# Conditioning chunks among the gate chunks, and the sample's key and value sums on VectorE, in a hybrid decoder layer

## The chip, the cores and the metric

The kernel runs on all 8 cores of one Trainium2 chip. Its time is the device time of the slowest core, in microseconds. PE is TensorE, ACT is ScalarE, DVE is VectorE, POOL is GpSimd, SP is SyncE, whose queue issues the weight transfers.

## What is computed

One layer of a conditioned decoder, for a prompt of 512 rows and 8 samples of one row, D = 2048, f32. Core c gives 64 prompt rows and sample c. Shortened:

```python
mod = silu(c) @ w_ada + b_ada                      # 6 x 2048, per group
h = rms_norm(x, g0) * (1 + mod[1]) + mod[0]
q, k, v, p, gb, gc, hc, gl = split(h @ w_in)       # q, k, v 768 wide, p, gb, gc, hc 512, gl 3 x 2048
br_a = ((pool(p) @ w_pool_grp) * pool_scale) @ w_pool_br
br_b = (gb * causal_conv3(gc * hc)) @ w_conv_br
br_c = dilated_window_attention(q, k, v, bias) @ w_attn_br
x = x + mod[2] * rms_norm((sigmoid(gl[0])*br_a + sigmoid(gl[1])*br_b + sigmoid(gl[2])*br_c) @ w_o, g1)
h2 = rms_norm(x, g2) * (1 + mod[4]) + mod[3]
u = causal_conv3(h2 @ w_up)
x = x + mod[5] * rms_norm((gelu(u_gate) * u_val) @ w_down, g3)
```

The new keys and values of prompt and sample are outputs too.

## The kernel before, in words

**The stream.** Every core reads all weights, cut by `lay_out_weights` into 672 chunks of 128 x 1024 f32 (512 KB), in the order that `schedule()` writes out by hand. SP issues chunk n into buffer n mod 11 of `raw` once PE has used chunk n - 11 (`w_used`). The order: 20 conditioning units ("ada", 8 chunks each), among which the 8 chunks each of "va" (values of head groups 1 and 2), "k" (their keys, two units of 4) and "kv0" (keys and values of group 0) stand at the places that `VA_BEFORE`, `K_BEFORE` and `KV0_BEFORE` give in numbers of conditioning chunks; then q (12 chunks), p, c, h, b (8 each), 12 gate units of 8, the branches (20), ada 20, w_o, ada 21 to 23, w_up, w_down.

**What a chunk costs.** A conditioning chunk goes to PE as it is, in f32: 2 matmuls of 512 columns into column groups of one bank (L581). Of every other chunk ACT makes `whi`, a copy in f32r (L1158, `HI` = 6 buffers), DVE makes `wlo` = raw - whi over the raw chunk (L1477), and PE multiplies by three products, hi x hi, lo x hi, hi x lo (L398 to L400): 6 matmuls for most chunks (97 rows: 81 of the prompt, the sample's at 96), 24 for a va or k chunk (512 rows), 12 for kv0. For va and k the sample's row goes extra, as two columns `hs` (high and low part of `xs_h`) with the chunk's hi and lo: L616 and L617, 32 matmuls of 512 columns in all, L600 and L601, 64 of 256 columns, into bank T. Their two rows are copied to `ksr` and `vsr` and added in `turn_q` (L457 to L463) by a product with `ones2`.

**Steps.** All other work hangs on the stream: `after(n, step)` places a step in an engine's program at chunk n, on PE before the chunk's matmuls, on ACT and DVE behind the chunk's whi or wlo. Each engine runs its program in order, so a step that waits holds back the chunks behind it. Of each conditioning unit u: ACT copies the bank (`mod_copy`, at 4 chunks behind the unit), PE sums the column groups and adds the bias row that a GpSimd transfer brings (`modulation`, at 7, 4 for the first two units), DVE takes it (`mod_out_`, at 8). Units 0 to 7 make scale and shift of h. At `QUARTER[i]` DVE and ACT build a quarter of h (`modulate`, `h_scale`, `h_high`, `h_low`).

**Front.** DVE's memsets, with relb's last, release GpSimd (`set_up`), which issues relb, onehot, xM and xW; `bias_rows` (PE, chunks 7 to 9) makes the relative-bias rows, `bias_out` (ACT) copies them, `squares`, `square_sums` and `sums` (chunks 8 to 13) give the norms.

**Attention.** After kv0 and modulation 19 GpSimd issues the 16 bias transfers, k_cache, v_cache and counts. `turned_q` (DVE) places q and the sample's new key; head h runs at `HEAD[h]`: `scores` (PE), `softmax` (DVE, +4), `exp` (ACT, +8), `turn_probs`, `probs`, `values`. `turn_rows` (PE, G0 + 8), GpSimd's pooling and convolution, `group`, `pooled` and `conv` stand between the gate chunks; G0 is the first gate chunk, Q0 the last of q.

Of the kernel before, what the change touches and what calls it, by code (L numbers as in the profile page):

```python
# [62 lines left out]
HI = 6  # L63

ADA_COL = (0, 4, 1, 5, 2, 6, 3, 7, *range(8, 24))
VA_BEFORE = (30, 38, 47, 54, 63, 70, 80, 87)
K_BEFORE = (94, 101, 107, 113, 119, 125, 131, 137)
KV0_BEFORE = (145, 147, 149, 151, 153, 155, 157, 159)


def schedule():
# [13 lines left out]
    for u in range(12):  # L85
        s += unit("gate", u)
# [136 lines left out]
def layer(nc, a, out):  # L223
# [9 lines left out]
    def region(start, end, *items):  # L233
        o, made = start, []
        for name, shape, dt in items:
# [55 lines left out]
    MS0 = at["top"]  # L291
    mod_sum = [place(f"mod_sum{i}", [P, 512]) for i in range(2)]
    vnew, = region(MS0, at["top"], ("vnew", [1, AW], F32))
# [3 lines left out]
    ksc = place("ksc", [P, NPAIR])  # L297
    q_p, q_s = place("q_p", [P, NPAIR, NR]), place("q_s", [P, NPAIR, NR])
    KM0 = at["top"]
# [3 lines left out]
    ones, relb, csig, ones2 = region(early, at["top"], ("ones", [P, P], F32), ("relb", [33, G * HG], F32), ("csig", [P, KD, 2], F32),  # L303
                                     ("ones2", [2, 1], F32))
# [5 lines left out]
    ksr, vsr = region(B0, at["top"], ("ksr", [2, AW], F32), ("vsr", [2, AW], F32))  # L310
# [8 lines left out]
    MOD = (M, S[2])  # L319
# [13 lines left out]
    hs_pre, hs_hi, hs_lo, sq_sum, smp_set, ks_zero = named("hs_pre", "hs_hi", "hs_lo", "sq_sum", "smp_set", "ks_zero")  # L333
# [3 lines left out]
    k_out, va_out, vs_row, vs_out = named("k_out", "va_out", "vs_row", "vs_out")  # L337
# [32 lines left out]
    def bank_of(kind, u):  # L370

        if kind == "ada":
            return MOD[u % 2]
# [7 lines left out]
    def tensor_program(pe):  # L381
# [30 lines left out]
        def sums(i):  # L412

            if i == 0:
                claim(S[0], "ssq")
                claim(S[1], "ssq")
                pe.wait_ge(set_up, 1)
# [32 lines left out]
        def turn_q():  # L450
# [3 lines left out]

            claim(B, "ks")
            for i in range(NPAIR):
                t = pe.matmul(B.ap[:, i:i + 1], ksr[:, i * P:(i + 1) * P], ones2, start=True, stop=True)  # L457
            signal(B, "ks", t)
            pe.wait_ge(vs_row, 2)
            claim(S[0], "vs0")  # L460
            signal(S[0], "vs0", pe.matmul(S[0].ap[0:1, 0:256], ones2, vsr[:, 0:256], start=True, stop=True))
            claim(S[1], "vs1")
            signal(S[1], "vs1", pe.matmul(S[1].ap[0:1, :], ones2, vsr[:, 256:AW], start=True, stop=True))  # L463
# [48 lines left out]
        def values(h):  # L512
            pe.wait_ge(pt_act, h + 1)
            pe.wait_ge(pt_dve, h + 1)
            if h == 0:
                pe.wait_ge(vs_in, 16)
# [1036 lines left out]
```

## Time and profile before

| | us |
|---|---|
| median of 3 runs | 1170.72 (1168.83 to 1171.61) |
| the profiled execution | 1173.66 |
| its span, slowest core (7) | 1171.9 |
| spans of the 8 cores | 1151.9 to 1171.9 |
| busy of core 7: PE, DVE, ACT, POOL | 1037.7, 743.5, 634.9, 153.1 |
| read from HBM | 364.62 MB, 312 GB/s over the span |

The profiled execution is longer than its span by what lies around the instructions of a core. "Busy" is the time in which an engine has an instruction in work. A matmul's record is longer than its distance to the next one, as they are pipelined: costs are taken from distances. The clock column of a stretch is the granted share of 2.4 GHz.

### The profile page before, as it was taken

The numbers are of one execution on the slowest core, as the hardware profiler recorded it, in microseconds if no ns is written. First come the engines' busy times: TensorE is split into PE (matmuls) and PEld (weight loads), VectorE is DVE, ScalarE is ACT, GpSimd is POOL, SyncE is SP. The second block draws the span as 40 slices with busy tenths as digits, with TensorE's granted clock in tenths as the row PEclk, the third lists the DMA queues.
The fourth block names the chain that finished last, engine by engine and source line by source line (L and its number), as shares of the span: only waits on it lengthen the run. The fifth ranks groups of instructions, "written<-read, shape, count | busy, mean of one in ns | idle before, by whom it ended". The sixth has DMA issues, their size and how long they took to land.

```text
span 1171.9 us, 12897 instructions; the slowest of 8 cores (1151.9 to 1171.9 us)
## 1 busy us (share of the span) xinstructions
PE 1037.7 (89%) x4654; PEld 623.3 (53%) x4654; DVE 743.5 (63%) x849; ACT 634.9 (54%) x785; POOL 153.1 (13%) x203
## 2 busy tenths in 40 slices
PE   3979998899997899999997987988898989999997
PEld 0224544545455576766754641556565656666554
DVE  0232352111254687877768862788889988998776
ACT  0422212111254677866764761677777777776764
POOL 3000040000003027000104002011211121210000
PEclk7689899999999899999999999999999999999999
DMA  8989999999999999999999999999999999999994
GB/s 275 312 263 330 327 320 328 311 334 325 324 333 258 324 296 324 308 276 315 286 327 323 337 319 334 325 324 327 321 327 319 323 327 320 324 330 326 326 333 156
DMA packets 103457, 366.73 MB, mean 313 GB/s; under 512 B 14923, under 2 KB 14939, under 8 KB 102456
## 3 DMA queue, kind: packets, MB, share of 16 engines
q1 hardware_dynamic: 97232, 352.91, 92.8%
q0 software_dynamic: 6160, 13.00, 4.2%
q8 instruction: 37, 0.61, 0.2%
q14 instruction: 26, 0.21, 0.1%
q10 hardware_dynamic: 2, 0.01, 0.0%
HBM read 364.62 MB, written 1.24 MB: 312 GB/s over the span
## 4 chain that ended last, share of the span: by engine, by line
DMA 40%; PE 39%; DVE 11%; ACT 5%; issue 3%; POOL 1%; SPq 0%; DVEq 0%; ACTq 0%
DMA raw<-in_weights 40%; DVE wlo L1477 8%; PE Y L398 8%; PE Y L400 7%; PE Y L399 7%; ACT whi L1158 4%; PE M L581 2%; DVE t L1419 2%; PE S L581 1%; PE S L502 1%; PE Y L409 1%; PE S L398 1%; PE S L399 1%; PE S L400 1%; ACT t L1090 1%
## 5 line engine op out<-in xcount | busy, mean ns | idle before, releaser
L1477 DVE TENSOR_TENSOR wlo<-raw,whi 128x1024 fp32r<-128x1024 f32 x480 | 589.8, 1258 | 255.3 <-ACT whi L1158 243.8
L1158 ACT CAST whi<-raw 128x1024 fp32r<-128x1024 f32 x480 | 500.0, 1051 | 330.0 <-DMA raw<-in_weights 289.7
L398 PE MATMUL Y<-whi,hMh 128*97 128x512 f32 x672 | 275.7, 410 | 47.0 <-DVE wlo L1477 46.6
L400 PE MATMUL Y<-wlo,hMh 128*97 128x512 f32 x672 | 267.9, 399 | 0.0
L399 PE MATMUL Y<-whi,hMl 128*97 128x512 f32 x672 | 267.2, 398 | 0.0
L398 PEld LDWEIGHTS Y<-whi,hMh 128*97 128x97 f32 x672 | 110.7, 165 | 119.6 <-DVE wlo L1477 78.4
L400 PEld LDWEIGHTS Y<-wlo,hMh 128*97 128x97 f32 x672 | 110.6, 165 | 47.3
L399 PEld LDWEIGHTS Y<-whi,hMl 128*97 128x97 f32 x672 | 110.8, 165 | 40.1 <-issue 0.5
L581 PE MATMUL M<-raw,cZ 128*32 128x512 f32 x384 | 70.7, 632 | 23.4 <-DMA raw<-in_weights 23.3
L581 PE MATMUL S<-raw,cZ 128*32 128x512 f32 x384 | 76.8, 623 | 12.0 <-DMA raw<-in_weights 11.9
L581 PEld LDWEIGHTS M<-raw,cZ 128*32 128x32 f32 x384 | 12.9, 111 | 63.7 <-DMA raw<-in_weights 39.6
L692 POOL DMA_DIRECT2D mod_sum<-in_b_ada x24 | 11.9, 495 | 254.8 <-PE B L440 147.7
L581 PEld LDWEIGHTS S<-raw,cZ 128*32 128x32 f32 x384 | 13.1, 110 | 56.4 <-DMA raw<-in_weights 34.1
L398 PE MATMUL Y<-whi,hWh 128*128 128x512 f32 x64 | 28.6, 448 | 15.0 <-DVE wlo L1477 15.0
L398 PE MATMUL Y<-whi,fH 128*97 128x512 f32 x88 | 35.9, 408 | 4.6 <-DVE wlo L1477 4.4
L400 PE MATMUL Y<-wlo,fH 128*97 128x512 f32 x88 | 34.7, 394 | 0.0
L399 PE MATMUL Y<-whi,fL 128*97 128x512 f32 x88 | 34.6, 393 | 0.0
L1419 DVE SCALAR_TENSOR_TENSOR t<-S,ffn_w,t 128x95 f32<-128x95 f32 x136 | 33.4, 308 | 0.6
L1199 DVE TENSOR_TENSOR sqW<-sqW 128x1024 f32<-128x1024 f32 x4 | 4.9, 1224 | 45.5 <-ACT sqW L888 45.5
L903 ACT COPY mod_sum<-S 98x512 f32<-98x512 f32 x12 | 7.0, 583 | 46.7 <-PE M L581 24.6
L903 ACT COPY mod_sum<-M 98x512 f32<-98x512 f32 x12 | 7.0, 580 | 43.4 <-PE S L581 24.1
L849 POOL DMA_DIRECT2D up_sb<-in_st_ffn x22 | 11.6, 527 | 142.4 <-ACTq L1076 142.4
(344 smaller groups left out, 1190.8 us busy)
## 6 DMA issues: line engine op xcount, KB each, us to landing
raw<-in_weights SPq DMA_DIRECT2D x672, 512.0 KB, 12.2
xW<-in_xW POOLq DMA_DIRECT2D x4, 1024.0 KB, 23.9
gate<-in_norm_g POOLq DMA_DIRECT2D x2, 776.0 KB, 13.4
bias<-d_bias POOLq DMA_DIRECT2D x4, 384.0 KB, 14.3
xM<-in_xM POOLq DMA_DIRECT2D x1, 776.0 KB, 13.4
scale<-in_norm_g POOLq DMA_DIRECT2D x1, 776.0 KB, 11.1
x<-in_xN POOLq DMA_DIRECT2D x1, 776.0 KB, 10.3
out_y<-mg SPq DMA_DIRECT2D x4, 128.0 KB, 2.3
```

Source lines behind the costliest of these rows:

```text
L398: pe.matmul(dst, xh, hi, start=first, stop=False, skip_group_check=True)
L399: pe.matmul(dst, xl, hi, start=False, stop=False, skip_group_check=True)
L400: return pe.matmul(dst, xh, lo, start=False, stop=last, skip_group_check=True)
L409: signal(bank, f"bias{g}", pe.matmul(bank.ap[0:HG, 0:n1 - n0], relb[:, g * HG:(g + 1) * HG], onehot[:, g, n0:n1], start=True, stop=True))
L502: pe.matmul(dst, q_p[rows, i, :], kT[rows, i, 0:w], start=True, stop=False, skip_group_check=True)
L581: t = pe.matmul(MOD[u % 2].ap[group, :], cZ[:, k, :], part(raw[n % RAW], i, 512), start=k < 4, stop=k >= KD - 4, tile_position=(0, k % 4 * ...
L692: gp.dma_start(mod_sum[u % 2][MB:MB + 1, :], a["b_ada"][:, ADA_COL[u] * 512:(ADA_COL[u] + 1) * 512]).then_inc(mod_bias[u % 2], 16)
L903: act.copy(mod_sum[u % 2][0:MB, :], MOD[u % 2].ap[0:MB, :]).then_inc(mod_row, 1)
L1090: act.mul(tt[u % 4][:, c, 2:NR], src[:, c, 2:NR], ffn_w[:, 2, w:w + 1]).then_inc(tap_out, 1)
L1158: act.copy(whi[m % HI], raw[n % RAW]).then_inc(w_hi, 1)
L1419: step(dve.scalar_tensor_tensor(out=t[:, c, 2:NR], in0=src[:, c, 2 - d:NR - d], scalar=ffn_w[:, i, w:w + 1], in1=t[:, c, 2:NR], op0=ALU.mu ...
L1477: dve.tensor_tensor(wlo[n % RAW], raw[n % RAW], whi[m % HI], ALU.subtract).then_inc(w_lo, 1)
```

## The change

- Conditioning units 16 to 19 leave the early stretch and stand before gate units 0, 3, 6 and 9; their banks are M alone. The early stretch has 128 conditioning chunks in place of 160, and the va, k and kv0 chunks stand closer.
- L600, L601, L616 and L617 go. DVE multiplies each raw va or k chunk by the sample's `xs_h` and adds up in `acc_v` and `acc_k` (`sample_products`), before it makes wlo; PE sums over the partitions with `ones` at the end of va, k 0 and k 1 (`sample_value_sum`, `sample_key_sum`).
- `bias_rows` moves to chunks 3 to 5, `bias_out` to 4 to 6; relb's memset comes first and releases GpSimd; the memsets of `q_p` and `q_s` pass to GpSimd, after the last use of acc_k.
- k_cache comes padded, as one contiguous row a partition, and `turned_q` waits for it. `HI` is 5. `HEAD`, `turn_rows` and the steps behind it take new places. GpSimd issues bias rows 16 and 17 behind the memsets of PTp and PTs, 18 and 19 behind the convolution, and no longer waits for modulation 19 before the bias transfers.

The core of the diff:

```diff
-HI = 6
+HI = 5
-VA_BEFORE = (30, 38, 47, 54, 63, 70, 80, 87)
-K_BEFORE = (94, 101, 107, 113, 119, 125, 131, 137)
-KV0_BEFORE = (145, 147, 149, 151, 153, 155, 157, 159)
+VA_BEFORE = (26, 32, 42, 47, 58, 63, 74, 79)
+K_BEFORE = (84, 89, 93, 98, 102, 107, 111, 115)
+KV0_BEFORE = (117, 118, 120, 121, 123, 124, 126, 127)
...
-    for n in range(160):
+    for n in range(128):
...
-    for u in range(12):
-        s += unit("gate", u)
+    for i in range(4):
+        s += unit("ada", 16 + i)
+        for u in range(3 * i, 3 * i + 3):
+            s += unit("gate", u)
...
-    MOD = (M, S[2])
+    MOD = [M if 16 <= u < 20 else (M, S[2])[u % 2] for u in range(24)]
...
-    HEAD = (Q0 + 17, G0 + 19, G0 + 44, G0 + 68)
+    HEAD = (Q0 + 17, G0 + 10, G0 + 42, G0 + 74)
-    QUARTER = [LAST["ada", 2 * i + 1] + (9 if i else 6) for i in range(4)]
+    QUARTER = [LAST["ada", 2 * i + 1] + 6 for i in range(4)]
...
+        def sample_value_sum():
+            pe.wait_ge(acc_step, 16)
+            claim(T, "sv")
+            for i in range(2):
+                t = pe.matmul(T.ap[0:1, :], ones[:, 0:1], acc_v[:, i, :], start=i == 0, stop=i == 1)
+            signal(T, "sv", t)
+        def sample_key_sum(u):
+            pe.wait_ge(acc_step, 32 + 16 * u)
+            claim(T, f"sk{u}")
+            for pair in range(2):
+                for i in range(4):
+                    t = pe.matmul(T.ap[:, pair:pair + 1], acc_k[:, i, pair * P:(pair + 1) * P], ones[:, 0:1], start=i == 0, stop=i == 3,
+                                  skip_group_check=True)
+            signal(T, f"sk{u}", t)
...
-            after(7 + g, bias_rows, g)
+            after(3 + g, bias_rows, g)
...
-            after(LAST["ada", u] + (4 if u < 2 else 7), modulation, u)
+            after(LAST["ada", u] + (4 if u < 8 else 7), modulation, u)
+        after(LAST["va", 0] + 3, sample_value_sum)
+            after(LAST["k", u] + 3, sample_key_sum, u)
...
-        after(G0 + 8, turn_rows)
-        after(G0 + 22, group)
+        after(G0 + 2, turn_rows)
+        after(G0 + 17, group)
...
-            after(LAST["ada", u] + (2 if u < 2 else 4), mod_copy, u)
+            after(LAST["ada", u] + (2 if u < 8 else 4), mod_copy, u)
...
-        after(G0 + 12, turned_rows)
-        after(G0 + 25, conv)
+        after(G0 + 6, turned_rows)
+        after(G0 + 20, conv)
...
+        gp.wait_ge(acc_used, 3)
+        gp.memset(q_p, 0.0).then_inc(q_zero, 1)
+        gp.memset(q_s, 0.0).then_inc(q_zero, 1)
         gp.wait_ge(w_used, KV_END + 1)
-        gp.wait_ge(B.full, B.filled("mod19"))
...
+        def sample_products(n, kind, u, q):
+            dve.wait_ge(raw_in[n % RAW], 16 * (n // RAW + 1))
+            acc, per, width, done = (acc_v, 2, 512, 0) if kind == "va" else (acc_k, 4, 256, 16 + 16 * u)
+            dve.wait_ge(acc_step, done + per * q)
+            if q == 0 and kind == "k":
+                dve.wait_ge(T.full, T.filled(f"sk{u - 1}" if u else "sv"))
+            for i in range(per):
+                k = per * q + i
+                chunk, x = raw[n % RAW][:, i * width:(i + 1) * width], xs_h[:, k:k + 1]
+                if q == 0:
+                    dve.tensor_scalar(acc[:, i, :], chunk, x, None, ALU.mult).then_inc(acc_step, 1)
+                else:
+                    dve.scalar_tensor_tensor(out=acc[:, i, :], in0=chunk, scalar=x, in1=acc[:, i, :],
+                                             op0=ALU.mult, op1=ALU.add).then_inc(acc_step, 1)
...
+                if kind in ("va", "k"):
+                    sample_products(n, kind, u, q)
+                    dve.wait_ge(acc_step, 2 * (q + 1) if kind == "va" else 16 + 16 * u + 4 * (q + 1))
                 dve.wait_ge(w_hi, m + 1)
                 dve.tensor_tensor(wlo[n % RAW], raw[n % RAW], whi[m % HI], ALU.subtract).then_inc(w_lo, 1)
```

## Rows read from the trace of the kernel before

**Rows 1.** The profile page, part 4: the chain that ended last, shares by engine.

```profile
DMA 40%; PE 39%; DVE 11%; ACT 5%; issue 3%; POOL 1%; SPq 0%; DVEq 0%; ACTq 0%
```

**Rows 2.** Windows, core 7: stretch, length, busy us of each engine, clock, DMA, GB/s.

```profile
0.00:10.00 10.00, 2.75 (x8) 0.38 (x8) 2.16 (x10) 1.51 (x2) 6.75 (x16) 1.00 0.71 187
0.00:85.00 85.00, 57.37 (x202) 15.16 (x202) 20.58 (x34) 21.85 (x28) 11.24 (x25) 0.74 0.90 281
85.00:200.00 115.00, 101.11 (x495) 56.79 (x496) 39.04 (x53) 21.53 (x30) 15.24 (x17) 0.91 0.99 329
200.00:337.00 137.00, 124.92 (x660) 66.09 (x659) 28.30 (x28) 27.81 (x38) 3.88 (x8) 0.99 0.99 323
337.00:396.00 59.00, 45.79 (x210) 29.89 (x209) 32.38 (x34) 32.63 (x41) 13.39 (x23) 0.94 1.01 294
396.00:448.00 52.00, 52.00 (x246) 36.44 (x245) 41.37 (x40) 36.08 (x40) 8.03 (x14) 0.97 0.96 309
448.00:604.00 156.00, 153.07 (x715) 105.61 (x714) 119.22 (x115) 110.91 (x125) 24.95 (x27) 0.99 0.97 304
575.00:590.00 15.00, 15.00 (x68) 10.58 (x68) 7.64 (x7) 5.27 (x5) 4.24 (x9) 1.00 0.96 257
700.00:1147.00 447.00, 401.71 (x1707) 251.85 (x1707) 369.55 (x461) 316.34 (x411) 63.08 (x82) 1.00 1.00 326
```

**Rows 3.** Timeline of PE in the first 40 us: start, busy us, what, idle before.

```profile
16.70 1.92 PE L581 MATMUL M<-raw,cZ 128*32 128x512 f32 x4 [3.20 <-DMA raw<-in_weights]
...
32.39 3.57 PE L409 MATMUL Y<-onehot_s,relb 33*4 33x512 f32 x4
...
36.21 1.92 PE L581 MATMUL M<-raw,cZ 128*32 128x512 f32 x4
```

**Rows 4.** DMA issues: KB each, us from issue to landing.

```profile
onehot_s<-in_onehot POOLq DMA_DIRECT2D x1, 433.1 KB, 9.5
...
k_s<-in_k_cache POOLq DMA_DIRECT2D x1, 384.0 KB, 22.7
```

**Rows 5.** The sigmoid copies of the twelve gate units.

```profile
L1014 ACT ACTIVATE sg<-Y x12: 585/598/599, 448.5 to 603.9; 97x512 f32<-97x512 f32 x12
```

**Rows 6.** Timeline of PE: key chunk, modulation, four conditioning chunks.

```profile
231.39 0.28 PE L600 MATMUL T<-whi,hs 128*2 128x256 f32 x1
231.51 0.28 PE L601 MATMUL T<-wlo,hs 128*2 128x256 f32 x1
...
237.59 1.10 PE L440 MATMUL B<-mod_sum,sel_rows_s 99*97 99x512 f32 x2
...
247.54 1.92 PE L581 MATMUL M<-raw,cZ 128*32 128x512 f32 x16
```

**Rows 7.** Timeline of PE: six one-column products of the sample's keys.

```profile
379.72 1.49 PE L457 MATMUL B<-ones,ksr 2*128 2x1 f32 x12
```

**Rows 8.** Timeline of DVE: four products of 128x512 in the first quarter of h.

```profile
68.50 2.74 DVE L1245 SCALAR_TENSOR_TENSOR xW<-xW,coef,rsb 128x512 f32<-128x512 f32 x4
```

**Rows 9.** The profile page, part 5: the making of wlo.

```profile
L1477 DVE TENSOR_TENSOR wlo<-raw,whi 128x1024 fp32r<-128x1024 f32 x480 | 589.8, 1258 | 255.3 <-ACT whi L1158 243.8
```

**Rows 10.** Timeline of GpSimd: first and last step of pooling and convolution.

```profile
446.83 1.42 POOL L771 TENSOR_TENSOR sA<-pT 128x384 f32<-128x384 f32 x1 [15.34 <-issue]
...
468.41 1.00 POOL L809 TENSOR_TENSOR cv<-cv,gbT 128x388 f32<-128x388 f32 x1
```

**Rows 11.** Timeline of PE at the first kv0 chunk.

```profile
300.36 0.50 PE L398 MATMUL Y<-whi,hWh 128*128 128x512 f32 x1 [2.21 <-DVE wlo L1477]
300.70 0.40 PE L399 MATMUL Y<-whi,hWl 128*128 128x512 f32 x1
300.94 0.39 PE L400 MATMUL Y<-wlo,hWh 128*128 128x512 f32 x1
...
301.80 0.63 PE L400 MATMUL Y<-wlo,hWh 128*97 128x512 f32 x1
302.22 0.63 PE L398 MATMUL Y<-whi,hWh 128*128 128x512 f32 x1
```

More of the change, by code:

```diff
@@ L580, in tensor_program @@
                     group = slice(k % 4 * ML, (k % 4 + 1) * ML)
-                    t = pe.matmul(MOD[u % 2].ap[group, :], cZ[:, k, :], part(raw[n % RAW], i, 512), start=k < 4, stop=k >= KD - 4,
+                    t = pe.matmul(MOD[u].ap[group, :], cZ[:, k, :], part(raw[n % RAW], i, 512), start=k < 4, stop=k >= KD - 4,
                                   tile_position=(0, k % 4 * ML))
@@ L590, in tensor_program @@
                 if q == 0:
-                    for bank in (*K_BANK[u], T):
+                    for bank in K_BANK[u]:
                         claim(bank, f"k{u}")
@@ L723, in pool_program @@
         step.settle()
-        step(gp.memset(ksr[:, 0:256], 0.0))
-        step(gp.memset(vsr[:, 0:256], 0.0))
-        step.settle()
-        gp.sem_inc(ks_zero, 1)
-        for u in range(10, 20):
+        for u in range(10, 16):
             mod_bias_row(u)
+        gp.wait_ge(acc_used, 3)
+        gp.memset(q_p, 0.0).then_inc(q_zero, 1)
+        gp.memset(q_s, 0.0).then_inc(q_zero, 1)
         gp.wait_ge(w_used, KV_END + 1)
-        gp.wait_ge(B.full, B.filled("mod19"))
         gp.dma_start(kmask, a["kmask"]).then_inc(km_in, 16)
@@ L902, in mod_copy @@
                 act.wait_ge(B.full, B.filled(f"mod{u - 2}"))
-            act.copy(mod_sum[u % 2][0:MB, :], MOD[u % 2].ap[0:MB, :]).then_inc(mod_row, 1)
+            act.copy(mod_sum[u % 2][0:MB, :], MOD[u].ap[0:MB, :]).then_inc(mod_row, 1)
             act.wait_ge(mod_row, u + 1)
-            act.sem_inc(MOD[u % 2].free, 1)
+            act.sem_inc(MOD[u].free, 1)
         def h_high(k):
@@ L920, in keys @@
             unit_done("k", u)
-            step(act.copy(ksr[:, (2 + 2 * u) * P:(4 + 2 * u) * P], T.ap[0:2, 0:256]))
+            act.wait_ge(T.full, T.filled(f"sk{u}"))
+            step(act.copy(ksc[:, 2 + 2 * u:4 + 2 * u], T.ap[:, 0:2]))
             for pair, bank in enumerate(K_BANK[u]):
@@ L940, in keys_values0 @@
                 step(act.copy(vn[0:n, b, 0:256], Y[b].ap[0:n, 256:512]))
-            step(act.copy(ksr[0:1, 0:256], Y[1].ap[S0 - P:S0 - P + 1, 0:256]))
-            step(act.copy(vsr[0:1, 0:256], Y[1].ap[S0 - P:S0 - P + 1, 256:512]))
+            step(act.copy(ksr, Y[1].ap[S0 - P:S0 - P + 1, 0:256]))
+            step(act.copy(vnew[:, 0:256], Y[1].ap[S0 - P:S0 - P + 1, 256:512]))
             step.settle()
@@ L958, in values @@
             act.wait_ge(hm_pre, 1)
-            step(act.copy(vsr[:, 256:AW], T.ap[0:2, :]))
+            act.wait_ge(T.full, T.filled("sv"))
+            step(act.copy(vnew[:, 256:AW], T.ap[0:1, :]))
             for b in range(2):
@@ L966, in values @@
             act.sem_inc(va_out, 1)
+            act.sem_inc(acc_used, 1)
         def key_mask():
@@ L970, in key_mask @@
             act.copy(kmb, kmask).then_inc(km_set, 1)
-        def sample_value():
-            for i, cols in enumerate((slice(0, 256), slice(256, AW))):
-                act.wait_ge(S[i].full, S[i].filled(f"vs{i}"))
-                step(act.copy(vnew[:, cols], S[i].ap[0:1, 0:cols.stop - cols.start]))
-                step.settle()
-                act.sem_inc(S[i].free, 1)
-                act.sem_inc(vs_out, 1)
         def rows_out(kind):
@@ L1105, in scalar_program @@
         for g in range(G):
-            after(min(8 + g, 9), bias_out, g)
+            after(4 + g, bias_out, g)
         for i in range(4):
@@ L1178, in vector_program @@
         turned = lambda bank, n: bank.ap[:, 0:n * NR].rearrange("p (k t) -> p k t", t=NR)
+        dve.memset(relb, 1.0).then_inc(set_up, 1)
         dve.memset(ones, 1.0)
@@ L1185, in vector_program @@
         step(dve.memset(onesr[:, SMP:NR], 0.0))
-        dve.memset(ones2, 1.0)
-        dve.memset(q_p, 0.0)
-        step(dve.memset(q_s, 0.0))
         step.settle()
-        dve.memset(relb, 1.0).then_inc(set_up, 1)
+        dve.sem_inc(set_up, 1)
         dve.wait_ge(c_in, 16)
@@ L1437, in vector_program @@
         for u in range(24):
-            after(LAST["ada", u] + (5 if u < 2 else 8), mod_out_, u)
+            after(LAST["ada", u] + (5 if u < 8 else 8), mod_out_, u)
         for i in range(4):
@@ L1448, in vector_program @@
         after(Q0 + 13, turned_q)
-        after(G0 + 12, turned_u)
-        after(G0 + 28, pooled_low)
-        after(G0 + 26, conv_low)
+        after(G0 + 6, turned_u)
+        after(G0 + 23, pooled_low)
+        after(G0 + 21, conv_low)
         for h in range(HG):
```

71 lines of the change are left out of this document (36 added, 35 removed).

## The prediction

> **What bounds the kernel now.** I read the page's chain of waits first: transfers hold 40% of it, TensorE (PE) 39% [rows 1]. Two bounds share the span, so I cut it into stretches at the kernel's own stages and read, for each, the bytes a second beside PE's busy time [rows 2]. From 700 to 1147 us the weight stream is the bound: 326 GB/s, DMA engines full, PE busy 401.7 of 447. I take that as the rate of an undisturbed stream; a 512 KB chunk then costs 1.61 us. All cores read 672 chunks before and after, so a gain can only be a stretch in which the stream runs below 326 and no longer does. The deficits: 0 to 85 us at 281 GB/s, 85 x (1 - 281/326) = 11.7 us; 85 to 337 at 329 and 323, about nothing; 337 to 396 at 294, 5.8 us; 396 to 448 at 309, 2.7 us; 448 to 604 at 304, 10.5 us. In the last two PE is busy 52.0 of 52 and 153.1 of 156: there PE is the bound. From 200 to 337 it is busy 124.9 of 137, with 12.1 us idle.
>
> **Front.** The first 10 us run at 187 GB/s [rows 2], a start-up of 4.3 us that stays; 7.4 of the 11.7 us remain. Their cause: three bias pieces stand at chunks 7 to 9, on PE from 32.39 [rows 3], and with the sums of squares behind them PE then has no break before it has caught up. Slots come free late, and the stream starves behind it. The change puts them at chunks 3 to 5, where PE sits idle some 3 us before each chunk (3.20 us before the one at 16.70 [rows 3]). A piece costs 36.21 - 32.39 = 3.8 us, so three nearly fill three such gaps. They need onehot: the transfer takes 9.5 us [rows 4] and its issue comes earlier, since relb's memset now leads DVE's list and the q memsets have left it. Bounds: 0 (clock and squares hold the sums back) to 7.4; I take 7, as the gaps are about as long as the pieces.
>
> **Gate stage.** Twelve sigmoid copies from 448.5 to 603.9 [rows 5] span 11 units, 88 chunks, 1.77 us each against 1.61 for the transfer. Of the 10.5 us, 575 to 590 runs at 257 GB/s, 3.2 us: x and gain rows are fetched there with DMA engines at 0.96, and they still will be. So 2.7 + 10.5 - 3.2 = 10.0 us can be regained. The change puts 32 conditioning chunks among the 96 gate chunks. A conditioning chunk costs PE 1.92/4 = 0.48 us, its unit's modulation 1.10 us [rows 6]. PE then needs 96 x 153.1/88 + 32 x 0.48 + 4 x 1.1 = 187 us in a stretch whose transfers take 128 x 1.61 = 206. A ring of 11 chunks (17.7 us) evens out the attention steps, whose starts are now 32 chunks apart, one in each group of 24 gate and 8 conditioning chunks. Bounds: 0 to 10; I take 10, since 19 us of slack is nearly twice the present deficit.
>
> **Early stretch, where the price is.** Between the last value chunk and the end of kv0 there were 89 chunks (73 conditioning), now 65 (49); the 16 k and kv0 chunks stay. PE's 124.9 us [rows 2] lose 24 x 0.48 = 11.5, three modulations 3.3, and 64 sample matmuls on key chunks at 231.51 - 231.39 = 0.12 us [rows 6], 7.7. (The 32 on value chunks go too, in a stretch with slack.) They gain the sums over partitions: the value sum is two 512-wide f32 matmuls, each like a modulation, 2.2 us; a key sum has 8 one-column matmuls, and 6 such took 1.49 us [rows 7], so 2.0 us, twice. That makes 124.9 - 22.5 + 6.2 = 108.6 us of work. Transfers take 65 x 1.61 = 104.7. PE becomes the bound, even without a stall. Stalls: DVE now does two or four products on a chunk before it may overwrite raw with wlo. Four 128x512 products of this type took 2.74 us [rows 8], 0.69 each; one of 256 columns is bounded by 0.34 and 0.69, I take 0.4, as the width halves and a fixed part stays. So a key chunk costs DVE 1.6 us before the 1.26 us of wlo [rows 9], partly beside whi. Where ACT or DVE first waits for PE (a copy or a modulation), PE waits for that sum. I see four such places: k's first chunk (values waits for the value sum, then three copies, whi, wlo: about 2.5), after modulations 9 and 12 (1.5 and 2.3) and kv0's first chunk, since the sample columns are copied at the position of kv0's second chunk, behind the last key sum (2). That is 8 us in place of the 12.1, most of which was waiting for data. 108.6 + 8 - 104.7 = 12 us late. The ring holds 17.7 us, less the key chunk in hand (24 matmuls, 5.6) and about 4 for a transfer (estimates), so 8 are covered and **4 are lost**. Bounds: 0 (all stalls under the ring) to 12 (ring no help). I take 4.5.
>
> **The rest.** The q memsets pass to GpSimd, idle there; cover: its wait for the end of kv0; price without it 1 us. k_cache, now 128 long rows in place of 768 of 512 B, is 0.4 of 2.9 MB in the dip of 337 to 396: its share of 5.8 us is 0.8, so 0 to -0.8, taken 0. DVE now waits for it before the first scores, with wlo of the following chunks behind, PE behind those: issued 9 us after kv0's end and 22.7 us under way [rows 4], it lands at 32 us, while DVE gets there after 25 chunks, 40 us: 0, or 8 if the queue slips by 16. One whi buffer fewer: ACT waits for a used one only where PE is behind and sets the pace itself; 0 to +1.6 (one chunk's time), taken 0. Row transposes and GpSimd's pooling keep their distance: the chain runs 446.83 to 469.4 [rows 10], 22.6 us, and ACT's conv step follows turned_rows by 14 chunks, 22.5 us: 0 to +1. Modulation rows 16 to 19 are 2 KB transfers behind GpSimd's steps, 40 chunks ahead of need: 0. HEAD and the final stages are otherwise as before.
>
> **Sum** against the profiled execution's 1173.66 us (span 1171.9): -7 - 10 + 4.5 = -12.5, so 1161.2. The median of the runs, 1170.72, lies 2.9 below the profiled one: **1158.2**, said as 1158. About 0.2%, 2.3 us, can be told from no change.
>
> **Rivals.** *Ring takes it all*: the early stretch never starves; the granted clock there is 0.99 [rows 2] and the 12.1 us idle show room. Against: transfers plus ring are 4 us short. -17: 1153.5. Chance 0.18.
>
> *Clock falls between gates*: conditioning chunks leave PE waiting for data 0.48 in 1.61 us. At 300.36, after 2.21 us idle, matmuls came 0.42 us apart for some 3 us, 1.2 GHz in place of 2.4, against 0.24 just before [rows 11]; ten of them, 1.9 us. Four such falls and a granted share like the 0.91 of 85 to 200 us turn 187 us of PE work into 203 and leave no slack: +5, 1163. Against: 700 to 1147 has PE busy 0.90 at 1.00. Chance 0.11. The Trainium skill, TensorE: Matmul & The Clock Gate, section on HAM oscillation, says that an array which waits for a transfer between short groups of matmuls is set back to the slow clock each time. The row at 300 agrees, the stretch from 700 does not; by that rule alone the four places would cost 4 x 1.9 = 7.6 us.
>
> *Gate stage is bound by its own order* (softmax, exp, transposes), not by PE's load: then only the front gains, 1168.2 + 1 = 1169. For it: PE's fullness contains waits the records hide. Against: PE's records leave only 2.9 of the 156 us open. Chance 0.08.
>
> *Slower: the denser early stretch.* Each of 8 key chunks waits today's 0.76 us (12.1/16) plus 1.6 us of products, each kv0 chunk 0.76, and the sums' waits add 5: 30 us idle. PE then needs 138.6 against 104.7 + 8, 26 us lost, net +9: 1180. It decides once the idle time passes 104.7 + 8 + 17 - 108.6 = 21 us, 1.3 a chunk. Against: PE is late there, so wlo is mostly made before it comes. Chance 0.11.
>
> **Numbers.** Forecast 0.52, rivals 0.18, 0.11, 0.08, 0.11. Faster 0.81, same 0.08 (the third rival), slower 0.11. The range leaves out the slower case and a little below: from 1149, where the early loss is 0 and the slowest core gains its whole deficit with the packets, to 1170.
>
> **What would show it.** Front: L409 matmuls before 30 us, 0 to 85 us above 300 GB/s. Gates: PE busy under 0.95 and 320 GB/s or more with four conditioning units inside. Early: from the first key chunk to kv0's end PE busy over 0.9, the GB/s below 320 at its end, idle before wlo-released matmuls near 8 us. It is wrong if the gate stretch stays at 304 GB/s, or if the early stretch takes over 130 us for its 65 chunks.

## The result, and the profile after

The changed kernel takes **1197.0 us** (median of 9 runs), the kernel before, on the same chip, 1171.5: a ratio of 1.0223, 95% interval 1.0206 to 1.0241. It is 2.2% slower, where a gain of 1.1% was forecast. In some runs the cores of a die have a lower granted clock and the time is some per cent longer; ratios and intervals, here and below, leave those runs out. The kernel's profiled execution, on core 7, again the slowest:

```profile
0.00:85.00 85.00, 64.27 (x236) 20.75 (x237) 23.79 (x37) 23.70 (x30) 11.43 (x25) 0.94 0.96 308
85.00:160.00 75.00, 60.81 (x325) 35.25 (x326) 26.03 (x45) 12.32 (x19) 5.12 (x7) 0.89 0.98 317
160.00:175.00 15.00, 1.61 (x6) 0.83 (x3) 13.94 (x12) 6.68 (x8) 8.31 (x6) 0.68 0.99 334
175.00:200.00 25.00, 21.87 (x93) 12.45 (x91) 7.54 (x11) 1.78 (x4) 0.55 (x1) 0.85 0.54 163
200.00:305.00 105.00, 94.63 (x442) 57.65 (x443) 31.43 (x47) 20.14 (x28) 3.54 (x7) 0.93 0.84 259
405.00:631.00 226.00, 206.74 (x979) 132.57 (x978) 141.52 (x136) 129.23 (x144) 32.06 (x42) 0.94 0.99 317
700.00:1170.00 470.00, 424.58 (x1810) 265.67 (x1808) 387.01 (x479) 333.77 (x432) 63.10 (x82) 1.00 1.00 327
```

These are windows of the changed kernel; the columns are those of [rows 2]. The first 85 us run at 308 GB/s in place of 281, and the stretch of the gates, 405 to 631 us here, at 317 in place of 304: both are faster, as was aimed at. The last row is as before. The loss stands between: from 160 to 175 us PE does 1.6 us of work, from 175 to 200 the stream moves 163 GB/s, and from 200 to 305, while the keys and kv0 are computed, 259. Before, 85 to 337 us ran at 323 to 329.

The page of the changed kernel says the same in its chain, where [rows 1] had transfers ahead of PE; VectorE now holds 14%, and h's products on line 1254 appear with 1%:

```profile
PE 44%; DMA 34%; DVE 14%; ACT 4%; issue 2%; POOL 1%; SPq 0%; DVEq 0%; ACTq 0%
DMA raw<-in_weights 34%; PE Y L401 9%; DVE wlo L1509 9%; PE Y L402 8%; PE Y L403 8%; ACT whi L1169 3%; PE S L602 2%; DVE t L1432 2%; PE M L602 2%; DVE xW L1254 1%; PE B L443 1%; PE S L519 1%; PE Y L618 1%; PE S L618 1%; ACT t L1102 1%
```

**A ledger of the loss.** A chunk is issued when the chunk 11 places ahead of it in the stream has been used and its buffer is free. So the issue of the chunk 11 behind a stage's last one tells when that stage was through. Medians over the eight cores, in us, counted from the weight transfers in the traces of before and after; the third line adds the prediction's own terms to the first (a chunk moved out of a stage is 1.61 us):

```
                      last value chunk   last kv0 chunk   last gate chunk   last chunk
before                     199.7             336.7            597.1          1141.9
after                      196.1             320.0            618.7          1162.9
before, as forecast        179.8             282.7            584.6
after minus forecast       +16.3             +37.3            +34.1
```

The forecast of 179.8 is 199.7 - 7 (front) - 8 x 1.61; of 282.7, 137.0 us more less 24 x 1.61 and plus the 4.5 of the early stretch; of 584.6, 260.4 more plus 32 x 1.61 less the 10 of the gates. The term of the gates came, and went past its bound of 10: -13.2 was measured where -10 stood. All of the error is ahead of them: 16.3 us by the last value chunk, where the prediction had "a stretch with slack", and another 21.0 us in the stretch of keys and kv0, on top of the 4.5 that it had lost there.

**The stop at 160 us.** The timeline of DVE and of GpSimd in the changed kernel, around the last quarter of h:

```profile
157.87 10.80 DVE L1254 SCALAR_TENSOR_TENSOR xW<-xW,coef,rsb 128x512 f32<-128x512 f32 x4
168.59 0.15 DVE L1261 TENSOR_TENSOR hs<-xs_h,hs 128x4 fp32r<-128x4 f32 x1
168.66 2.73 DVE L1263 SCALAR_TENSOR_TENSOR hWl<-xW,modc,hWh 128x512 fp32r<-128x512 f32 x4
171.31 1.40 DVE L1499 SCALAR_TENSOR_TENSOR acc_v<-raw,xs_h,acc_v 128x512 f32<-128x512 f32 x2
172.75 1.23 DVE L1509 TENSOR_TENSOR wlo<-raw,whi 128x1024 fp32r<-128x1024 f32 x1
```

```profile
157.86 3.21 POOL L727 TENSOR_TENSOR xM<-xM,rsb 128x1552 f32<-128x1552 f32 x1 [0.35 <-DVEq L1251]
161.15 3.12 POOL L729 TENSOR_TENSOR xM<-xM,coef 128x1552 f32<-128x1552 f32 x1
164.34 3.11 POOL L731 TENSOR_TENSOR xM<-xM,modc 128x1552 f32<-128x1552 f32 x1
```

and of PE, at value chunk q 6, at k's first chunk, after modulations 9 and 12, and at kv0's first chunk:

```profile
174.03 0.79 PE L401 MATMUL Y<-whi,hWh 128*128 128x512 f32 x1 [13.39 <-DVE wlo L1509]
...
203.28 0.79 PE L618 MATMUL Y<-hWh,whi 128*128 128x512 f32 x1 [3.73 <-DVE wlo L1509]
...
216.34 0.67 PE L618 MATMUL Y<-hWh,whi 128*128 128x512 f32 x1 [2.07 <-DVE wlo L1509]
...
266.27 0.50 PE L618 MATMUL S<-hWh,whi 128*128 128x512 f32 x1 [2.94 <-DVE wlo L1509]
...
286.97 0.47 PE L401 MATMUL Y<-whi,hWh 128*128 128x512 f32 x1 [2.08 <-ACT hWl L951]
```

The four products of h, 2.74 us in the first quarter [rows 8], take 10.80 here: GpSimd, released by the same coefficients, starts on its half of the last quarter (the rows of xM) 0.01 us ahead. ScalarE reads each product as it is ready:

```profile
161.66 0.72 ACT L930 ACTIVATE hWh<-xW,modc 128x512 fp32r<-128x512 f32 x1 [3.71 <-DVE xW L1254]
164.85 0.72 ACT L930 ACTIVATE hWh<-xW,modc 128x512 fp32r<-128x512 f32 x1 [2.47 <-DVE xW L1254]
168.04 1.38 ACT L930 ACTIVATE hWh<-xW,modc 128x512 fp32r<-128x512 f32 x2 [2.47 <-DVE xW L1254]
```

So a product of DVE ends some 0.6 us after one of GpSimd's has ended, at 161.07, 164.27 and 167.45. The Trainium skill, SBUF — State Buffer, section Who interferes with whom, says that a VectorE instruction with two inputs in SBUF contends with a GpSimd instruction that reads SBUF, and that the one issued second is blocked until the first ends; the four rows agree with it. Behind the products stand hWl, the value sums and wlo of value chunk q 6, and PE waits 13.39 us for that wlo. It then works at the 1.2 GHz level of its clock until 178.9 (matmuls 0.43 us apart, then 0.23).

The collision was there before:

```profile
160.86 10.84 DVE L1245 SCALAR_TENSOR_TENSOR xW<-xW,coef,rsb 128x512 f32<-128x512 f32 x4
```

```profile
160.85 3.24 POOL L711 TENSOR_TENSOR xM<-xM,rsb 128x1552 f32<-128x1552 f32 x1 [0.35 <-DVEq L1242]
```

But value chunk q 6 stood 9 chunks behind the place of the last quarter; the change has the quarters and the chunks moved by different amounts, and it stands 5 behind. PE had work for the time then (it waited 1.8 us before modulation 7 and 2.6 before value chunk q 6), and has none now. For the second and third quarter, whose products take 2.74 us in both kernels, the distance fell from 8 to 6 and 5 too, and PE waits longer there as well. After:

```profile
106.39 0.79 PE L401 MATMUL Y<-whi,hWh 128*128 128x512 f32 x1 [6.32 <-DVE wlo L1509]
...
135.86 0.80 PE L401 MATMUL Y<-whi,hWh 128*128 128x512 f32 x1 [4.21 <-DVE wlo L1509]
```

Before:

```profile
117.80 0.80 PE L398 MATMUL Y<-whi,hWh 128*128 128x512 f32 x1 [1.90 <-DVE wlo L1477]
...
146.89 0.50 PE L398 MATMUL Y<-whi,hWh 128*128 128x512 f32 x1 [2.33 <-DVE wlo L1477]
...
178.00 0.50 PE L398 MATMUL Y<-whi,hWh 128*128 128x512 f32 x1 [2.59 <-DVE wlo L1477]
```

Together these three waits are 23.9 us on core 7 in place of 6.8, 17.1 more: about the 16.3 of the ledger.

**The four stalls that were named** are the last four rows of PE under "The stop at 160 us": 10.8 us in all, forecast 8. DVE's products for the sample's sums are near the forecast too: means of 0.75 us on 512 columns (0.69) and 0.48 on 256 (0.4).

### The profile page after: what moved, and what is told of

Read it like the earlier page. It is cut to its first block, busy times and chain, and to the rows that moved or that the text cites. A ratio compares the mean times of both kernels' runs of the same rounds, so it can differ in the third digit from the quotient of the medians.

```text
span 1194.7 us, 12832 instructions; the slowest of 8 cores (1174.9 to 1194.7 us)
## 1 busy us (share of the span) xinstructions
PE 1039.0 (87%) x4582; PEld 630.3 (53%) x4582; DVE 765.7 (64%) x895; ACT 635.6 (53%) x783; POOL 151.5 (13%) x203
## 4 chain that ended last, share of the span: by engine, by line
PE 44%; DMA 34%; DVE 14%; ACT 4%; issue 2%; POOL 1%; SPq 0%; DVEq 0%; ACTq 0%
DMA raw<-in_weights 34%; PE Y L401 9%; DVE wlo L1509 9%; PE Y L402 8%; PE Y L403 8%; ACT whi L1169 3%; PE S L602 2%; DVE t L1432 2%; PE M L602 2%; DVE xW L1254 1%; PE B L443 1%; PE S L519 1%; PE Y L618 1%; PE S L618 1%; ACT t L1102 1%
## 5 line engine op out<-in xcount | busy, mean ns | idle before, releaser
L1169 ACT CAST whi<-raw 128x1024 fp32r<-128x1024 f32 x480 | 501.7, 1051 | 319.2 <-DMA raw<-in_weights 282.7
L401 PE MATMUL Y<-whi,hMh 128*97 128x512 f32 x672 | 281.3, 419 | 58.1 <-DVE wlo L1509 57.9
L402 PE MATMUL Y<-whi,hMl 128*97 128x512 f32 x672 | 271.0, 403 | 0.0
L602 PE MATMUL M<-raw,cZ 128*32 128x512 f32 x448 | 83.5, 638 | 16.6 <-DMA raw<-in_weights 16.6
L602 PE MATMUL S<-raw,cZ 128*32 128x512 f32 x320 | 65.0, 624 | 12.0 <-DMA raw<-in_weights 11.8
L401 PEld LDWEIGHTS Y<-whi,hWh 128*128 128x128 f32 x64 | 13.1, 205 | 48.5 <-DVE wlo L1509 38.7
L602 PEld LDWEIGHTS S<-raw,cZ 128*32 128x32 f32 x320 | 10.6, 109 | 49.0 <-DMA raw<-in_weights 31.7
## 6 DMA issues: line engine op xcount, KB each, us to landing
gate<-in_norm_g POOLq DMA_DIRECT2D x2, 776.0 KB, 13.2
```

What stands on the lines that cost most here:

```text
L401: pe.matmul(dst, xh, hi, start=first, stop=False, skip_group_check=True)
L402: pe.matmul(dst, xl, hi, start=False, stop=False, skip_group_check=True)
L602: t = pe.matmul(MOD[u].ap[group, :], cZ[:, k, :], part(raw[n % RAW], i, 512), start=k < 4, stop=k >= KD - 4, tile_position=(0, k % 4 * ML))
L1169: act.copy(whi[m % HI], raw[n % RAW]).then_inc(w_hi, 1)
```

## The experiments

Kernels were tried on several chips, which differ by 1% in the time of the kernel before. Ratios are always to the kernel before on the same chip, and stage times are compared only between kernels of one chip. "Theory A" in the first expectations is the collision of GpSimd and DVE at the last quarter of h.

### One part at a time

The front alone (bias rows at chunks 3 to 5 and relb's memset first):

```
-            after(7 + g, bias_rows, g)
+            after(3 + g, bias_rows, g)
...
```

> The kernel before with only the front part of the change: bias rows at chunks 3 to 5, relb's memset first. Both theories: 7 us less than before, about 1164, ratio 0.994. If it is over 1170, the front part was never worth what its stretch (0 to 85 us) shows.

Only two of its runs count, 1155.7 and 1160.1 us, beside 1163.1 for the kernel before: too few for a ratio, and taken up again below.

Everything but the four moved units (the stream's order, distances and bank use of before; sums on DVE, front, padded cache, five buffers):

> The changed kernel without the move: 160 conditioning chunks early, the old places of va, k, kv0, quarters and heads; DVE makes the sample's sums, the front part and the padded key cache stay. Theory A (the loss is the value chunks that stand too close behind the last quarter of h, which DVE makes slowly while GpSimd works on xM): about 1163, near front_only. Theory C (DVE's products delay each chunk's wlo and cost by themselves): over 1175, 10 us or more above front_only.

1168.9 us, ratio 1.0052 (1.0016 to 1.0089): between the two theories' figures, 1163 and over 1175. The loss of 2.2% comes with the moved order, or with the order and the rest together; the rest alone brings no gain either.

Everything but the sums on DVE (they go back to TensorE):

> The changed kernel, but the sample's keys and values stay matmuls on PE, as before. Theory A: the hole before the seventh value chunk stays, PE has some 14 us more work in a stretch where it is late: 1200 to 1208. Theory C (DVE's products are the loss): below 1185.

1188.4 us, ratio 1.0221 (1.0149 to 1.0293). The changed kernel was not run on this chip; at its ratio of 1.0223 it would take 1189 us here (an estimate), so theory A's 3 to 11 us more did not come, nor theory C's 12 or more less. The interval is wide; what the traces of this group say of the sums comes below.

The changed kernel with GpSimd's products behind the wlo of value chunk q 6:

```
         gp.wait_ge(coef_done, 4)
+        gp.wait_ge(w_lo, 7)
```

> The changed kernel; GpSimd begins its three products on xM only when wlo of the seventh value chunk is made, so they no longer run beside DVE's last four h products. Theory A: those take 0.7 us each, not 2.7, PE's idle time before the seventh value chunk falls from 13 to 5 or 6 us, the total falls by 8 to 10 us, to 1187 to 1189. Theory B (PE is overloaded in the early stretch whatever the stalls): the hole shrinks, the total stays within 3 us of 1197, as the backlog behind it sets the time.

Ratio 1.0137 (1.0037 to 1.0238), from two runs, 1183.8 and 1173.7 us. The trace of this kernel shows the mechanism undone. DVE, PE and GpSimd:

```profile
156.76 2.74 DVE L1255 SCALAR_TENSOR_TENSOR xW<-xW,coef,rsb 128x512 f32<-128x512 f32 x4
```

```profile
164.86 0.80 PE L401 MATMUL Y<-whi,hWh 128*128 128x512 f32 x1 [4.42 <-DVE wlo L1510]
```

```profile
164.96 3.20 POOL L728 TENSOR_TENSOR xM<-xM,rsb 128x1552 f32<-128x1552 f32 x1 [8.55 <-DVE wlo L1510]
168.24 2.79 POOL L730 TENSOR_TENSOR xM<-xM,coef 128x1552 f32<-128x1552 f32 x1
171.11 2.79 POOL L732 TENSOR_TENSOR xM<-xM,modc 128x1552 f32<-128x1552 f32 x1
```

10.80 us became 2.74 and PE's wait of 13.39 us became 4.42. The same instruction, the same tiles, the same place: only GpSimd's work stands elsewhere. That the collision makes two thirds of the stop is shown: 9 us of the 13.4 went. Chunk 92 was issued at 172.6, beside 180.8 in the kernel of this chip that has the collision and its sums on TensorE. That the whole kernel is faster for it is likely and not shown, as the interval of the ratio holds the changed kernel's 1.022.

### Distances, sums and a buffer, on one chip

Value chunks back to 8 or 9 chunks behind their quarters, GpSimd as in the changed kernel:

```
-VA_BEFORE = (26, 32, 42, 47, 58, 63, 74, 79)
-K_BEFORE = (84, 89, 93, 98, 102, 107, 111, 115)
+VA_BEFORE = (29, 36, 45, 51, 61, 67, 77, 83)
+K_BEFORE = (87, 91, 95, 99, 103, 107, 111, 115)
```

> The changed kernel once more, as the measure for the other three on this chip. All theories: 1.020 to 1.025 of the kernel before (1187 to 1192 us where the kernel before takes 1163).

> The changed kernel with the value chunks each 3 to 4 chunks later (and the key chunks before 107 up to 3 later), so that the first value chunk that needs a quarter of h stands 8 to 9 chunks behind the quarter's place, as before the change, and not 5 or 6. GpSimd's products stay where they were. Theory A (the distance between a quarter of h and its value chunk is what the schedule lost: TensorE's waits for whi/wlo of value chunks were 6.3, 4.2 and 13.4 us on core 7 after the change, 1.9, 2.3 and 1.8 before): the three waits fall below 3 us each, chunk 92 is issued 10 to 16 us earlier than in the changed kernel, and the time is 10 to 16 us shorter (ratio to before 1.008 to 1.013). Theory B (the early stretch is short of VectorE time and of clock whatever the places): chunk 92 up to 4 us earlier, time within 5 us of the changed kernel. Theory C (only the collision with GpSimd counts): between, 8 to 10 us, as with GpSimd's products later, and the waits of 6.3 and 4.2 us stay.

> The same with the sample's keys and values summed on TensorE as before the change (front, order of the stream, padded cache and five high-half buffers as in the changed kernel). Theory V (sums on VectorE cost about 10 us by their waits and products, beside what the places cost): another 8 to 12 us shorter than with the later value chunks alone, ratio to before 0.998 to 1.003. Rival W (the 12 us that sums on TensorE gave at chunk 152 were the same stalls seen twice): within 4 us of the kernel with later value chunks alone. If the order of the stream gives what was forecast once its stalls are gone, this kernel is at 0.990.

> The kernel before with the front part of the change and with five buffers for the high halves of the weights in place of six, nothing else. Theory V (sums on VectorE account for the 1.005 of the kernel that has all but the moved units): five buffers cost nothing, ratio to before 0.993 to 0.997, and the issue of chunk 671 comes as in the kernel with the front part alone. Rival H (TensorE's input runs out sooner with five buffers, all along the kernel, and that is most of the 10 us): ratio 1.001 or more.

Measured: the changed kernel 1.0215 (1.0195 to 1.0236); with later value chunks 1.0222 (1.0159 to 1.0286); with these and the sums on TensorE 1.0107 (1.0064 to 1.0150); before with front and five buffers 1.0009 (0.9984 to 1.0033), between theory V and rival H. The 1.008 to 1.013 of theory A did not come, nor the 0.998 to 1.003 of theory V, though the last step has V's size. Issue times, medians over cores (and the spread over cores at the end of kv0):

```
                       chunk 92  behind last value  behind last kv0  behind last gate
changed kernel          182.1         195.0         319.0 (313-321)       620.3
later value chunks      166.5         189.3         309.3 (303-329)       613.4
and sums on TensorE     166.3         188.0         299.4 (296-301)       604.4
```

The later value chunks shorten the three waits of core 7 to 2.9, 3.3 and 4.6 us. The 15.6 us by chunk 92 are those that theory A named, but they flatter: at that point the changed kernel has used seven value chunks, this one six. Where both have used all eight and no key chunk (the issue of chunk 101, 198.6 and 189.3 us), 9.3 are left. The median core keeps them to the end of kv0 (9.7), has 6.9 of them behind the last gate chunk and 4.8 at chunk 671, and yet the time is not better. The slowest cores, 0 and 1, are later than any of the changed kernel already at the end of kv0 (329 and 327). Windows of 200 to 300 us, later value chunks, core 0 and core 2:

```profile
200.00:300.00 100.00, 91.39 (x374) 57.58 (x374) 28.00 (x45) 15.41 (x23) 3.05 (x6) 0.75 0.74 219
...
200.00:300.00 100.00, 90.45 (x431) 54.94 (x429) 33.27 (x46) 22.19 (x29) 3.05 (x6) 0.95 0.82 263
```

The same with the sums on TensorE, core 0:

```profile
200.00:300.00 100.00, 96.40 (x480) 55.25 (x479) 24.98 (x23) 25.40 (x37) 5.81 (x12) 1.00 0.89 289
```

and the kernel before with the front alone, core 0:

```profile
200.00:300.00 100.00, 97.92 (x476) 53.65 (x477) 14.41 (x15) 15.71 (x24) 2.92 (x6) 0.81 0.96 305
```

Two things must be kept apart here. Cores 0 and 1 (0.75 and 0.77) have matmuls 0.26 us apart where the others have 0.23, a granted clock of 0.81 before any wait is added. That falls on pairs of cores in other kernels of this study too, with the sums on TensorE as well: the row of the front alone shows it. It says nothing of the sums. On the other six cores of the kernel with later value chunks the clock is 0.91 to 0.97 and PE idles 9.6 us of the 100; with the sums on TensorE it is 1.00 on all eight and PE idles 3.6. From chunk 101 to the end of kv0 these six cores take 118 to 122 us, and all eight cores 111.4 with the sums on TensorE, which has the products with the sample's column to do besides. Cores 0 and 1 take 137 and 135.

What a stall does to the clock is seen in PE's timeline of the kernel with later value chunks on core 0, behind modulation 9:

```profile
221.40 0.55 PE L618 MATMUL Y<-hWh,whi 128*128 128x512 f32 x1 [2.74 <-DVE wlo L1509]
...
222.31 0.49 PE L618 MATMUL Y<-hWh,whi 128*128 128x512 f32 x1
222.59 0.63 PE L619 MATMUL Y<-hWl,whi 128*128 128x512 f32 x1
223.02 0.63 PE L620 MATMUL Y<-hWh,wlo 128*128 128x512 f32 x1
```

Soon after 2.74 us idle, from 222.6 on, the matmuls come 0.43 us apart, at the 1.2 GHz level of the clock, where 0.26 stood before. The stalls were priced at their idle time in the prediction, and the falls of the clock looked for between the gates; they came here, behind the waits that the sums on DVE bring. How much of the 7 to 11 us is idle time and how much the clock is not separated: no experiment set the clock.

With four units moved, then, the sums on DVE cost 7 to 11 us between the last value chunk and the end of kv0, and as a ratio 1.1 points, give or take 0.8. The traces of the first group agree: from chunk 97 to the end of kv0 the kernel with GpSimd's later products (sums on DVE) takes 123.6 us, the median over the cores, the one with the sums on TensorE 117.0. That the latter's ratio was still the changed kernel's is within its interval; it has a stop of 12.0 us at value chunk q 6.

### Front and buffers again

> The kernel before with the front part of the change alone, once more, with more rounds: is it faster than the kernel before by more than can be told from no change? Theory F (the front gives its 6 to 7 us and nothing takes them back later): ratio 0.992 to 0.996. Rival (the ring or a late stage gives them back): 0.998 to 1.002.

> The same with five buffers for the high halves in place of six, on the same chip as the one with six. Theory H (a buffer fewer costs 6 to 7 us, spread over the span): 0.005 to 0.007 above the ratio of the kernel with the front part alone, chunk 671 some 7 us later. Rival (the two looks at it on different chips misled): within 0.002 of it.

The front alone 0.9994 (0.9971 to 1.0018), with five buffers 1.0030 (1.0003 to 1.0056). The 0.4 points between them are the price of one buffer fewer, taken as 0 (to 1.6 us) in the prediction; the intervals overlap, so it is likely rather than shown, and it lies between theory H and its rival. In the traces the two are together until the end of kv0 (330.2 and 330.0 us), and 3.7 us apart behind the last gate chunk (589.8 and 593.5). For the front, the last group of kernels had a trace of the kernel before on the same chip:

> The kernel before itself, for its own trace on the chip of the two beside it. All theories: ratio 1.000.

> The front part alone, beside a trace of the kernel before from the same chip. Theory G (the 7 us gained by chunk 30 are given back while the value chunks are used, because TensorE is the bound there): the issue of chunk 30 is 7 to 8 us earlier than before, that of chunk 92 only 0 to 4, ratio 0.998 to 1.001. Rival (the gain is kept, and the earlier 0.9994 was noise of the slowest core): 6 to 7 us earlier at every later chunk, ratio 0.993 to 0.996.

Ratio 0.9976 (0.9948 to 1.0005). Issue times, medians over cores:

```
chunk            30     41     92     105    184    323    671
before          66.9   92.4  171.0  200.9  322.1  577.9  1138.3
front alone     58.1   88.5  167.0  197.5  320.6  577.6  1137.5
```

The front gains 8.8 us by chunk 30 and has 3.9 of them at chunk 41, whose slot the first value chunk frees; 3.4 are left at the last value chunk, 1.5 at chunk 184, 0.3 at 323. The mechanism at the front was forecast rightly, its worth not: the sum took 7 us as kept to the end. The two ratios of the front alone leave room for a gain of 0.3 to 0.5% at most. The windows of both kernels, core 5, 85 to 200 us (kernel before, then front alone):

```profile
85.00:200.00 115.00, 100.12 (x482) 54.42 (x483) 39.19 (x53) 21.58 (x30) 15.54 (x17) 0.90 1.00 327
```

```profile
85.00:200.00 115.00, 100.83 (x511) 52.82 (x509) 39.56 (x53) 24.68 (x35) 15.05 (x16) 0.91 0.98 319
```

327 GB/s (329 on core 7 of the first trace) had been read as a stretch without a deficit, PE having slack. It was two things at once: the stream was full because it had been behind and was catching up, and PE, busy 100 of 115 us at a clock of 0.90, left little more to gain. A stream that comes in less late finds PE with no time for it and falls to 319.

GpSimd's later products in the order of before, with the front:

> The front part, and GpSimd's three products on xM put behind the wlo of value chunk q 6, in the order of the kernel before. Theory G': VectorE is 8 us earlier at the last quarter of h, TensorE's waits before modulation 7 and value chunk q 6 (1.8 and 2.6 us before) shrink, and as TensorE is the bound there 2 to 4 us are kept: ratio 0.995 to 0.999, the fastest kernel of the study. Rival (nine chunks hide it wholly): as the front part alone.

1.0012 (0.9979 to 1.0045): no gain is seen, as the rival said of nine chunks of distance.

### How much the moved units cost

Two kernels: four units moved, with every remedy (later value chunks, sums on TensorE, GpSimd later), and two units moved, 18 and 19, one ahead of six gate units each, with later value chunks and the sums on TensorE. Both keep the front, the padded cache and five buffers. The core of the second, against the kernel before:

```
-    for n in range(128):
+    for n in range(144):
...
-    for i in range(4):
-        s += unit("ada", 16 + i)
-        for u in range(3 * i, 3 * i + 3):
+    for i in range(2):
+        s += unit("ada", 18 + i)
+        for u in range(6 * i, 6 * i + 6):
...
```

> Two conditioning units between the gate units in place of four; value chunks 8 to 9 behind their quarters of h, sums on TensorE, front, padded cache and five high-half buffers as in the kernel with later value chunks and sums on TensorE (1.011 there). Theory D (the conditioning chunks between the early value, key and kv0 chunks are where TensorE catches up; each one moved away is paid for as soon as TensorE is the bound there, while the gate stage needs few): with 16 chunks moved the early stretch from the last value chunk to the end of kv0 keeps its pace, the gate stage still gains 4 to 8 us, ratio 0.995 to 1.002. Rival E (the loss lies in the gate stage's own interleaving: bank waits, transfers on other queues): no better than 1.008.

1.0257 (1.0223 to 1.0290), no better than the changed kernel. Its own timelines of PE and of GpSimd show a reason:

```profile
454.27 1.99 PE L441 MATMUL B<-mod_sum,sel_rows_s 99*97 99x512 f32 x2 [13.85 <-issue]
```

```profile
450.50 1.00 POOL L809 TENSOR_TENSOR cv<-cv,gbT 128x388 f32<-128x388 f32 x1
451.45 1.07 POOL L693 DMA_DIRECT2D mod_sum<-in_b_ada  x2
```

The bias row of unit 18's modulation was asked for only behind the convolution on GpSimd's queue. That is the changed kernel's place for it, harmless there because unit 18 comes half a stage later. With the two rows ahead of the pooling:

> The kernel with two moved units again, with the bias rows of units 18 and 19 asked for before the pooling steps on GpSimd's queue and not behind them. In the first form TensorE stood 13.9 us (440.4 to 454.3 on core 7) before unit 18's modulation, whose bias row was issued at 451.4. Theory D (as before: with 16 chunks moved the early stretch keeps most of its pace): the 13.9 us are gone, ratio 0.998 to 1.008, chunk 323 some 15 to 20 us earlier than in the first form. Rival E (the gate stage's order costs whatever moves in): ratio above 1.015.

> Four units moved, value chunks 8 to 9 behind their quarters, sums on TensorE, and GpSimd's three products on xM behind the last quarter of h as well. Theory A (with 9 chunks between them, VectorE's 10.8 us beside GpSimd are hidden): within 3 us of the same kernel without it (ratio 1.006 to 1.015). Rival (VectorE's own list is late through the collision and feeds the key chunks late): 4 to 8 us better, 1.001 to 1.006.

> The kernel before itself, for its own trace on the chip of the two kernels beside it: stage times of kernels on different chips differ by about 1%, and only this one tells which stage of the other two is faster or slower. All theories: ratio 1.000.

Two units 1.0119 (1.0061 to 1.0177), four units with every remedy 1.0142 (1.0060 to 1.0224). On the four units GpSimd's later place shows no effect once the distance is 9, within the intervals (1.0107 without it). Issue times on this chip, medians over cores:

```
                behind last value  behind last kv0  behind last gate  last chunk
before                197.5             334.7            590.7          1127.5
two units             187.6             315.2            602.9          1139.3
four units            188.3             301.1            601.4          1138.9
```

Take the four units. Their 32 chunks are 51.5 us of stream. Out of the early part they save 33.6 us, the front's share included; in the part of the gates they cost 44.3 (300.3 in place of 256.0), so that part regains 7.2 us, near the 10 forecast. The net is 10.7 us later. With two units it is 19.5 saved, 31.7 paid: theory D's proportion doesn't hold, as half the move costs as much. Its 16 chunks are 25.8 us, so 6.3 us of loss are in the early part and 5.9 in the gates. The order there (heads, transposes) I had respaced, and the fewer buffer may hold 3 to 4 of the 5.9 by the traces above; neither was taken apart. The bands of theory D, 0.995 to 1.002 and then 0.998 to 1.008, were missed, and so was rival E's 1.015.

In sum: with the old distances and the sums on TensorE four moved units still lose 1.1 to 1.4 points, the likely 0.4 of the buffer among them; the sums on DVE make about the rest of the 2.2. The shorter distances cost 9 us of issue time at the last value chunk, and the run times do not resolve what is left of them at the end.

## Why the prediction was wrong

**What bounds the kernel**: the reading of 85 to 337 us as a stretch with no deficit, in which PE's 12 to 14 us idle are slack, was the root error. 323 to 329 GB/s beside PE busy 88 to 91% at a clock of 0.91 to 0.99 was a balance of both. Before, the chunks from the last value chunk to kv0's end (88 and after the change 64; the prediction counted 89 and 65) took 137.0 us, 1.56 each, below the prediction's own 1.61 of an undisturbed stream: the stream was catching up there, as PE was over the conditioning chunks.

**Front, -7**: forecast the right size (8.8 by chunk 30) and the right cause, and wrong as a term of the sum: in the order of before 0.3 us of it are left at chunk 323.

**Gate stage, -10**: about right. -13.2 on the ledger of the changed kernel, -7.2 with every remedy, 317 GB/s in place of 304, where 320 had been named. That the size is so near is in part luck: the same stretch of the kernel before took 260.4, 256.0 and 258.5 us in its three traces. PE's share is 0.91, under the 0.95 named.

**Value chunks, 0 ("in a stretch with slack")**: +16.3, the first step that failed: a term put at nothing. The prediction listed what each moved chunk costs by itself and never laid the new distance between a quarter's place and its first value chunk beside the old (5 or 6 against 8 or 9), nor looked at the last quarter, whose products last 10.84 us in the trace of before. It had taken its duration, 2.74, from the first quarter, which has no GpSimd beside it, as the second and third. The mean over all sixteen, 1.25 us in place of 0.69, shows it:

```profile
L1245 DVE SCALAR_TENSOR_TENSOR xW<-xW,coef,rsb 128x512 f32<-128x512 f32 x16 | 19.1, 1252 | 0.6
```

**Keys and kv0, +4.5**: 25.5, the second, 21.0 more than forecast. PE's work and the four stalls were near (108.6 + 8 = 116.6 us forecast, 123.9 measured). Of the 21.0 us, 7.3 lie between these two; the clock of 0.93 and the waits for DVE stand there. 7.4 are the ring's cover: of 11.9 us late 4.5 were taken as lost, when PE entered that stretch 16.3 us later than forecast with nothing in hand. The last 6.3 are the base: 104.7 us were taken for the transfers, but the stretch before, catching up, would leave 98.4 of its 137.0 after 24 chunks less. The mark set for it, more than 130 us for the 65 chunks, was not reached.

**The rivals**: the slower one named the right stage and a right part of the mechanism (DVE's work on key chunks, the point at which PE's idle time passes the ring) but priced it at +9 us, 1180, where +26 came. The falling clock was real, but it cost before key chunks; in the gates it was 0.94 in place of 0.99, and the gain there came all the same.

**The buffer, 0 (to +1.6)**: likely +4 us.

## What to carry to other kernels

When a producer's place and its consumer's place both move, write down the distance between them, in chunks, before and after, for every pair, and take the duration of the slowest instance, not of the first. Where the stream is full beside an engine that is 90% busy, ask whether both are catching up before calling either's idle time slack: of the 51.5 us of light chunks moved out here 17.9 were not saved, and the stage that took them in gave back 7.2. A gain at the head of a pipeline counts only if the next stage can follow; look for it at the issue of later chunks.

## What the runs showed of the hardware that was not expected

Four products with two inputs in SBUF, 0.69 us each alone, took 10.80 us beside GpSimd's operations of 3.1 to 3.2 us, and GpSimd's were hardly longer for it (3.20, 2.79 and 2.79 us without the products beside them, 3.21, 3.12 and 3.11 with them). Three of the products ended about 0.6 us behind one of GpSimd's.

Of two kernels that differ in where the sample's sums are made, the one with waits of 1.6 to 2.9 us before key chunks had a granted clock of 0.91 to 0.97 over the same 100 us on six of its cores, the other, with waits of 1.2 us, 1.00. The longer waits were followed by matmuls 0.43 us apart, the 1.2 GHz level, so the cost of such a wait was more than its length.

In single executions the granted clock of a pair of cores stood at 0.81 for tens of us, with matmuls 0.26 us apart in place of 0.23: cores 0 and 1 with the front alone (0.81 over 200 to 300 us; their 88 chunks from the last value chunk to kv0's end took 145 and 146 us, the other cores' 134 to 136), cores 0 and 1 with the later value chunks. A profile of the slowest core can be that of such a pair.
